# A transformer block and two hybrid layers on one core: the first weight unit of a layer is rounded between the squares of its input norm

**Profile.** One profiled execution on the slowest core, in us unless ns is written; L12 is line 12 of the kernel. 1 busy time (PEld: TensorE's weight loads), 2 busy tenths in 40 slices (PEclk: granted clock), 3 DMA queues, 4 the chain that ended last, 5 costly groups with the idle time before them and its releaser, 6 DMA issues.

```text
span 2367.1 us, 37107 instructions
## 1 busy us (share of the span) xinstructions
PE 2267.3 (96%) x15890; PEld 2112.2 (89%) x15890; DVE 1612.4 (68%) x2021; ACT 1184.4 (50%) x1403; POOL 0.2 (0%) x4
## 2 busy tenths in 40 slices
PE   8989899999899999999998999799999999998997
PEld 7878788888799889999888999799889999998997
DVE  8986799999696558446546664696667445656764
ACT  3424477777453544434854444353544436745442
POOL 0000000000000000000000000000000000000000
PEclk9999799999999999999999999899999999999999
DMA  8443399999454434444334445254334444343542
GB/s 327 154 178 131 134 371 374 371 374 366 195 178 143 143 107 176 145 143 161 107 107 160 145 177 175 111 180 158 125 129 174 144 160 143 107 155 133 194 176 92
DMA packets 62324, 427.43 MB, mean 181 GB/s; under 512 B 7632, under 2 KB 9936, under 8 KB 11728
## 3 DMA queue, kind: packets, MB, share of 16 engines
q1 hardware_dynamic: 62160, 425.06, 49.4%
HBM read 423.99 MB, written 1.05 MB: 180 GB/s over the span
## 4 chain that ended last, share of the span: by engine, by line
PE 88%; DVE 7%; ACT 3%; issue 2%; DMA 0%; SPq 0%; ACTq 0%; DVEq 0%
PE banks L1801 60%; PE banks L1819 9%; PE quad L1819 5%; ACT area_y_rounded L656 1%; PE single L1536 1%; DVE area_y L2273 1%; PE quad L464 1%; PE quad L1536 1%; PE single L576 1%; PE quad L527 1%; PE quad L563 1%; PE quad L551 1%; PE quad L511 1%; PE quad L566 1%; DVE slot_rounded L992 0%
## 5 line engine op out<-in xcount | busy, mean ns | idle before, releaser
L1801 PE MATMUL banks<-spare_rounded,slot_rounded 128*128 128x272 f32 (+1 forms) x2176 | 626.3, 288 | 0.0
L1801 PE MATMUL banks<-spare_rounded,area_y_rounded 128*128 128x272 f32 (+1 forms) x1504 | 441.2, 293 | 13.8 <-DVE hn_rounded L981 13.8
L1801 PE MATMUL banks<-area_x_rounded,slot_rounded 128*128 128x272 f32 (+1 forms) x1568 | 446.7, 285 | 0.0
L1801 PE MATMUL banks<-hn_rounded,area_y_rounded 128*128 128x272 f32 (+1 forms) x1504 | 433.8, 288 | 0.0
L992 DVE TENSOR_TENSOR slot_rounded<-slot,area_y_rounded 128x2048 fp32r<-128x2048 f32 x118 | 269.7, 2290 | 221.3 <-ACT area_y_rounded L656 220.9
L1801 PEld LDWEIGHTS banks<-spare_rounded,slot_rounded 128*128 128x128 f32 x2176 | 414.9, 191 | 0.0
L1801 PEld LDWEIGHTS banks<-spare_rounded,area_y_rounded 128*128 128x128 f32 x1504 | 288.2, 192 | 17.7 <-DVE hn_rounded L981 14.7
L1801 PEld LDWEIGHTS banks<-area_x_rounded,slot_rounded 128*128 128x128 f32 x1568 | 296.4, 189 | 0.0
L1801 PEld LDWEIGHTS banks<-hn_rounded,area_y_rounded 128*128 128x128 f32 x1504 | 287.8, 191 | 0.1
L656 ACT ACTIVATE area_y_rounded<-slot 128x2048 fp32r<-128x2048 f32 x118 | 223.9, 1906 | 58.0 <-PE banks L1801 58.0
L992 DVE TENSOR_TENSOR slot_rounded<-slot,area_x_rounded 128x2048 fp32r<-128x2048 f32 x52 | 119.0, 2291 | 93.5 <-ACT area_x_rounded L656 93.4
(11 more groups left out here) (547 smaller groups left out, 5236.9 us busy)
## 6 DMA issues: line engine op xcount, KB each, us to landing
slot<-in_units_second SPq DMA_DIRECT2D x236, 1024.0 KB, 4.8
slot<-in_units_moe SPq DMA_DIRECT2D x100, 1024.0 KB, 5.3
slot<-in_units_first SPq DMA_DIRECT2D x32, 1024.0 KB, 5.0
spare<-in_units_moe SPq DMA_DIRECT2D x20, 1024.0 KB, 5.5
spare<-in_units_first SPq DMA_DIRECT2D x6, 1024.0 KB, 4.9
slot<-in_units_second SPq DMA_DIRECT2D x8, 768.0 KB, 4.1
slot<-in_units_first SPq DMA_DIRECT2D x2, 576.0 KB, 3.7
h<-in_x SPq DMA_DIRECT2D x1, 1024.0 KB, 6.1
```

The source lines that it names most:

```text
L1801: ins = nc.tensor.matmul(out, weights[w], x[a], start=start and i == 0, stop=stop and i == 2, **kw)
```

**Starting point.**

| what | value |
|---|---|
| median of three runs | 2370.85 us |
| the profiled execution: own time, span | 2368.9 us, 2367.1 us |
| TensorE (PE) busy | 2267.3 us, 96% |
| VectorE (DVE) busy | 1612.4 us, 68% |
| ScalarE (ACT) busy | 1184.4 us, 50% |
| mean granted TensorE clock | 0.978 of full |
| moved by DMA | 427.43 MB, mean 181 GB/s |

**Reference program.**

```python
def hybrid_layer(h_res, valid, w_in, ...):
    h = rmsnorm(h_res, n_mix_pre)
    proj = jnp.einsum('bld,de->ble', h, w_in)
    (a_b, a_c, a_x, s_z, s_xbc, s_dt, r_q, r_k, r_v, r_g, sb_q, sb_k, sb_v, gate_logits) = jnp.split(proj, IN_SPLITS_2, axis=-1)
    y_a = short_conv_mixer(a_b, a_c, a_x, conv_a, valid)
    y_b = ssd_mixer(s_z, s_xbc, s_dt, ...)
    y_c = retention_mixer(r_q, r_k, r_v, r_g, valid)
    y_d = stick_breaking_mixer(sb_q, sb_k, sb_v, valid)
    up = jnp.einsum('blnw,nwd->blnd', jnp.stack([y_a, y_b, y_c, y_d], axis=2), w_branch)
    merged = jnp.sum(jax.nn.sigmoid(gate_logits.reshape(b, L, N_BRANCH, D_MODEL)) * up, axis=2)
    h_res = h_res + rmsnorm(merged @ w_out, n_mix_post)
    f_gate, f_up = jnp.split(rmsnorm(h_res, n_ffn_pre) @ w_ffn_in, 2, axis=-1)
    return h_res + rmsnorm((jax.nn.silu(f_gate) * f_up) @ w_ffn_out, n_ffn_post)
```

**Modification.** Four things. **The first rounding moves**: ScalarE's copy of unit 0 is issued after the square of the first pair and ahead of that of the second, and no longer after the last. **Places turn by one**: the first three places for highs are used in the order third, first, second, so that unit 0 goes to the third. **The table follows**: unit 32 (`ret_q[0]`) is now behind unit 30 (`up[0][-3]`), and unit 33 (`ret_q[2]`) has no entry any more, so it stands behind unit 30, 3 units back; unit 34 stays behind unit 31. **Slots rotate over both layers**: unit u of layer L goes to slot (122 L + u) % 5, the number of landings is counted through both layers, and a load waits for exactly the unit that held its slot: in layer 0 for the matching expert unit, in layer 1 for units 117 to 121 of layer 0.

```diff
--- before.py
+++ after.py
@@ -140,7 +140,7 @@
         for part in (self.z, self.conv[2::3], *self.gate, *self.up, self.ret_q, self.ret_g, self.sb_q, self.out, *self.ff, *[c for pair in self.down for c in pair]):
             for g in part:
                 g.queries = True
-        behind = {self.ret_q[2].unit: self.up[0][-1].unit, self.sb_q[2].unit: self.up[1][-1].unit}
+        behind = {self.ret_q[0].unit: self.up[0][-3].unit, self.sb_q[2].unit: self.up[1][-1].unit}
         self.high_behind = {unit: behind[unit] if unit in behind else unit - 3 for unit in self.mixer_split}
 
         self.split_from = self.ff[0][0].unit
@@ -151,7 +151,15 @@
             self.first_use.setdefault(g.unit, g.index)
             self.last_use[g.unit] = g.index
 
-        self.slot = {u: (u % LAYER_SLOTS, u // LAYER_SLOTS + 1) for u in range(len(self.units))}
+    def slot(self, L, u):
+
+        n = L * len(self.units) + u
+        return n % LAYER_SLOTS, n // LAYER_SLOTS + 1
+
+    def slot_before(self, L, u):
+
+        n = L * len(self.units) + u - LAYER_SLOTS
+        return n // len(self.units), n % len(self.units)
 
     def new_unit(self, size):
         self.units.append(size)
@@ -311,7 +319,7 @@
 
     def multiply(g, x, tiles):
 
-        slot = plan.slot[g.unit][0]
+        slot = plan.slot(L, g.unit)[0]
         low = m.slots_low[slot]
         if g.unit in plan.mixer_split:
             high = m.mixer_high[plan.mixer_split.index(g.unit)]
@@ -631,15 +639,16 @@
 
     bank = lambda g: m.gemm[g.bank][:, Q if g.queries else slice(0, T)]
 
-    def stream_squares(n_residual, cols):
+    def stream_squares(n_residual, cols, beside=None):
 
         for pair in range(KT // 2):
+            if beside and pair == 1:
+                beside()
 
             act.wait_ge(s.residual.sem, s.residual.at(L, n_residual + pair + 1))
             both = slice(2 * pair, 2 * pair + 2)
             tick(f(m.th[:, both, cols], m.h[:, both, cols], ACT.Square), s.stream_squared)
 
-    stream_squares(-KT // 2, slice(0, T))
     mixer_highs = []
 
     def mixer_high():
@@ -647,9 +656,9 @@
         n = len(mixer_highs)
         unit = plan.mixer_split[n]
         mixer_highs.append(unit)
-        slot, nth = plan.slot[unit]
-
-        act.wait_ge(m.landed[slot].sem, m.landed[slot].at(L, 16 * nth))
+        slot, nth = plan.slot(L, unit)
+
+        act.wait_ge(m.landed[slot].sem, m.landed[slot].at(0, 16 * nth))
         if unit >= 3:
 
             act.wait_ge(s.gemm.sem, s.gemm.at(L, plan.last_use[plan.high_behind[unit]] + 1))
@@ -661,7 +670,7 @@
         while len(mixer_highs) < len(plan.mixer_split) and plan.high_behind[plan.mixer_split[len(mixer_highs)]] <= whole:
             mixer_high()
 
-    mixer_high()
+    stream_squares(-KT // 2, slice(0, T), mixer_high)
     root(1, m.single[:, 0:T], m.root[:, :], 1.0 / D)
     mixer_high()
     mixer_high()
@@ -987,7 +996,7 @@
         n = len(mixer_lows)
         unit = plan.mixer_split[n]
         mixer_lows.append(unit)
-        slot = plan.slot[unit][0]
+        slot = plan.slot(L, unit)[0]
         v.wait_ge(s.mix_high.sem, s.mix_high.at(L, n + 1))
         tt(m.slots_low[slot][:, :], m.slots[slot][:, :], m.mixer_high[n].bitcast(F32), ALU.subtract).then_inc(s.mix_low.sem, 1)
         s.mix_low.n += 1
@@ -1261,7 +1270,7 @@
         if n >= plan.split_units:
             return
         unit = plan.split_from + n
-        slot, size = plan.slot[unit][0], plan.units[unit]
+        slot, size = plan.slot(L, unit)[0], plan.units[unit]
         v.wait_ge(s.weight_high.sem, s.weight_high.at(L, n + 1))
         tick(tt(m.slots_low[slot][:, 0:size], m.slots[slot][:, 0:size], m.high[n % 3][:, 0:size].bitcast(F32), ALU.subtract), s.weight_low)
 
@@ -1346,11 +1355,12 @@
 def second_sync(sp, nc, m, s, plan, L, weights):
 
     for u, size in enumerate(plan.units):
-        slot = u % LAYER_SLOTS
-        if u >= LAYER_SLOTS:
-            sp.wait_ge(s.gemm.sem, s.gemm.at(L, plan.last_use[u - LAYER_SLOTS] + 1))
+        slot = plan.slot(L, u)[0]
+        if L or u >= LAYER_SLOTS:
+            layer, held = plan.slot_before(L, u)
+            sp.wait_ge(s.gemm.sem, s.gemm.at(layer, plan.last_use[held] + 1))
         else:
-            sp.wait_ge(s.gemm.sem, s.gemm.at(L, m.before[slot]))
+            sp.wait_ge(s.gemm.sem, s.gemm.at(0, u + 1 - SLOTS))
         sp.dma_start(m.slots[slot][:, 0:size], weights[L * len(plan.units) + u, :, 0:size]).then_inc(m.landed[slot].sem, 16)
 
 
@@ -2754,7 +2764,7 @@
         a = Area(rounded("mt", 2 * T))
         m.dt_high, m.dt_low = a.cut(KT, SSD_HEADS), a.cut(KT, SSD_HEADS)
         m.mixer_high = []
-        for places, first_unit, end in ((in_y, 0, plan.ret_q[0].unit), (beside_q["ret"], plan.ret_q[0].unit, plan.ret_k[0].unit),
+        for places, first_unit, end in ((in_y[2:] + in_y[:2], 0, plan.ret_q[0].unit), (beside_q["ret"], plan.ret_q[0].unit, plan.ret_k[0].unit),
                                         (in_x, plan.ret_k[0].unit, plan.sb_q[0].unit), (beside_q["sb"], plan.sb_q[0].unit, plan.sb_k[0].unit),
                                         (in_y, plan.sb_k[0].unit, plan.out[0].unit),
                                         (beside_out, plan.out[0].unit, len(plan.units))):
@@ -2902,15 +2912,11 @@
         s.residual_first = Signal(s.residual.sem)
 
         in_first = [len([u for u in range(len(first.units)) if u % SLOTS == i]) for i in range(SLOTS)]
-        in_layer = [len([u for u in range(len(plan.units)) if u % LAYER_SLOTS == i]) for i in range(LAYER_SLOTS)]
         sems = [sem(f"landed{i}") for i in range(SLOTS)]
         m.landed_first = [Signal(sems[i]) for i in range(SLOTS)]
         m.landed_moe = [Signal(sems[i], 0, 16 * in_first[i]) for i in range(SLOTS)]
-        m.landed = [Signal(sems[i], 16 * in_layer[i], 16 * (in_first[i] + len(moe.units) // SLOTS)) for i in range(LAYER_SLOTS)]
-
-        m.before = [max(i + 1 - SLOTS,
-                        max(plan.last_use[u] for u in range(len(plan.units)) if u % LAYER_SLOTS == i) + 1 - len(plan.groups))
-                    for i in range(LAYER_SLOTS)]
+        m.landed = [Signal(sems[i], 0, 16 * (in_first[i] + len(moe.units) // SLOTS)) for i in range(LAYER_SLOTS)]
+
         s.moe_high = Signal(sem("moe_high"))
         s.moe_low = Signal(sem("moe_low"))
         s.moe_tanh = Signal(sem("moe_tanh"))
```

**After the run.** The kernel needs nearly the same time, 0.25% more.

The changed kernel takes **2375.03 us** (median of 11 runs, 2372.72 to 2382.3) beside 2370.32 us for the kernel before on the same chip (11 runs). The ratio is 1.0025 with a 95% interval of 1.0017 to 1.0033: slower by 5.9 us, between 4.0 and 7.8. The forecast was 7.1 us over the median known then.

The account below looks back on a forecast made before the run. TensorE's work plus its waits was taken to bound the kernel (88% of the chain). Terms -0.1 - 1.1 + 0 + 5.1 + 3.4 = +7.3 us on the 2370.85 us median gave 2378 us, range 2371.5 to 2381.45.

Parts of the forecast that it names:

- Layer 0's start: First square to root in layer 0: copy leaves the chain, squares and sums replace it; 0.1 us gained.
- the 0.75 us loss: Layer 0's start: loss if the table load took the skill's 2.7 us; the prediction went by the trace's 1.28 us.
- Layer 1's start: Copy fits gaps between layer 1's squares, VectorE's reciprocal starts sooner, first high part comes earlier: 1.1 us gained.
- The loads: Slot rotation only releases the first loads of either layer earlier, and DMA isn't in the chain: 0 us.
- The heads: Units 32 and 33 rounded together at head 13: new 2.9 us wait before mix 14 per layer, 5.1 us lost.
- The clock: Both new waits at the heads are followed by a stretch at 1.2 GHz: 3.4 us lost, bounds 0 and 5.1.
- The rival in which the clock holds behind both waits: The heads' waits come but no half rate follows: 3.9 us remain, 2374.75 us; chance 0.18.
- one stretch of two: Half rate follows only one of the two new head waits: 2376.45 us, counted to the forecast.
- The rival in which the starts are saved from half rate: Shorter waits before the first products keep 2.4 GHz, saving 4.1 us: total 2370.65 us; chance 0.08.
- The sum: All terms together: +7.3 us on the median of 2370.85 us, giving 2378 us.
- The rival in which the heads' wait is given back: A later wait for ScalarE or VectorE returns the heads' 5.1 us; only starts count: -1.2, 2369.65 us; chance 0.08.

Follow-up runs that it names:

- the table alone: The kernel before with only the changed table and the turned places: 2381.21 us, ratio 1.0044.
- the run with the units apart: The changed kernel with unit 33 rounded behind unit 31 again, so only unit 32 is rounded at head 13: 2371.11 us, ratio 1.0000.
- units 1 and 2 between the highs: Changed kernel, unit 33 behind 31, unit 32 rounded at head 15, unit 0 copied before first square, units 1, 2 copied after second, fourth highs: 0.9982 and 0.9984.

**Why the prediction was right.**

**Layer 0's start (0.1 us predicted, 0.0 measured).** The step was right in its mechanism: the copy leaves the chain, squares and sums slide into its place. The sums were to end at 638.3, 5.97 us behind the first square; they end 6.08 behind it. The table load took 1.28 us again and lies beside the sums, so the longer figure of the Trainium skill (ScalarE: Activation LUTs, Table sets) wouldn't have held; the 0.75 us loss worked out from it didn't come.

**Layer 1's start (1.1 predicted, 1.2 measured).** The second square slips by 0.8 us and the last one not at all; the sums end 7.10 us behind the first square (7.15 predicted); the first high part starts 11.12 us behind it, where it was 12.28.

**The loads (0).** Shown by the run with the rotation alone, at 1.0000.

**The heads (5.1 predicted, 5.0 measured).** Waits of 2.85 and 3.06 us came for the 2.9 forecast, and single waits of 0.35 and 0.54 went. The price was read from the same pair of roundings at head 15 in the trace of before, which is why it fits to a tenth.

**The clock (3.4 predicted).** This is the mis-sized term. The step said that both new waits would be followed by a stretch at 1.2 GHz. In one profile of the changed kernel one was, in the other both were, in that of the table alone one, for twice as long: behind four of six waits. 1.7 to 3.4 us is what stands directly behind them. The step took its rule from one wait of 2.4 us with each outcome, and from the lengths of the waits; the thirteen profiles in the last section show that the length doesn't sort them. Over the whole run the loss rose by 3.3 us in the first profile and 4.8 in the second, near the forecast in size, but partly from stretches that have nothing to do with the heads (one near 1132 us in the first profile has no counterpart in the second). That the total came out near the forecast is in part luck. The rival in which the clock holds behind both waits falls; with one stretch of two it was counted to the forecast, as 2376.45, and the first profile shows just that. The rival in which the starts are saved from half rate falls too: TensorE's wait there became 5.5 us, as it said, and layer 1's first products still run at half rate (0.43 us apiece in the profiles, where 0.29 is full speed).

**The sum.** +7.3 us was predicted, +5.9 [4.0, 7.8] measured, and the median of before was 0.5 us lower beside the runs of after. The rival in which the heads' wait is given back falls by the run with the units apart: take the wait away, and the loss goes with it.

**What to carry to other kernels.**

Where every engine runs in the order of the program, a table that says when a buffer comes free also says what the work stands in front of: read, for each entry that changes, which instruction now queues behind it, and look for the same pair elsewhere in the trace to price it. A shorter wait on the list of waits is no gain by itself: count from a fixed event to the first product, as at layer 0's start, where 1.4 us of wait went and nothing was won. Put filler work where its engine is idle ahead of the chain (here ahead of the first square: 1.4 us in layer 0, though nothing gained in layer 1), not into a chain that only looks loose, and let the work that the next engine waits for go first.

**What was not expected of the hardware.**

The same wait of 2.85 us in the same kernel was followed by a granted clock of 1.00 in one execution and of 0.63 over 4.5 us in another. The Trainium skill (TensorE: Matmul & The Clock Gate, Part 1) says that the array is throttled by default and activity releases it; the rows at half rate behind the waits agree, and the row at 1.00 shows that not every such wait brings the throttle back. The same part says that the number of slow matmuls at a kernel's start varies from run to run of one kernel; the two profiles show the like in the middle of a kernel. No run here shows what decided between the two executions.

The kept profiles hold more of the same (line numbers of the kernel before). The wait of 2.4 us at line 442 in layer 0 was followed by half rate in twelve of the thirteen profiles; the wait of 2.4 us at line 1869, ahead of layer 0's start, in five, and in eight the clock stayed at 1.00. Before the change it stayed (1.00), in the first profile of the changed kernel it did not (0.61 over 3.2 us from 629.0), though the change doesn't touch that place. So of two waits of one length one nearly always brings half rate and the other mostly not, and a forecast from a single row at each is a guess. And the time lost to half rate varied from kernel to kernel (35.5 to 44.0 us by the sum over 1-us stretches) by as much as the whole effect under study: with 5.0 us more of waits, the table alone cost 10.4. It varied within one kernel too: the last one (units 1 and 2 between the highs) lost 37 us in its profile at 2364.89 and 43 in the one at 2372.33.
